# All tokens loaded behind the first weight chunk, gates and scores 13 steps sooner, and PSUM copies moved to ScalarE

## The edit

- The three loads of `x_all` go out behind chunk 0 instead of behind chunks 4, 5 and 6. Sums of squares stand at steps 1, 3 and 5 (before 8, 11, 14).
- The 12 transposes of `x_all_T` stand at steps 11, 13, ... 33 (before 20 to 52), the 16 gate products at steps 38 to 75 (before 58 to 96); the rows, scores, probabilities and y blocks follow 9 to 18 steps sooner.
- The copies of `x_all_T` out of PSUM are four `activation` of ScalarE for each group instead of one `tensor_tensor` of VectorE. The bias of the gates is added on ScalarE too.
- ScalarE evacuates both banks of every strip before `pb0`; VectorE keeps the second bank of later strips.
- Of the row operations, `a_row`, the exponents and `m_row` move from VectorE to GpSimd.
- `v_by_sequence` is made with `tensor_tensor` and a broadcast column instead of `tensor_scalar`.
- Chunks are cut by a function: the one that holds the state (`c_own`) stands alone, and the others may hold one step; the last six steps land one by one where they are second in a chunk, as in the last three chunks before.

```diff
-X_SQ, SQE = 8, 3
+X_SQ, SQE = 1, 2
-X_AT = [START[ID["k00"]] + (2 * b - 12 if b < 6 else 4 * (b - 6)) for b in range(len(XB))]
-GATES_AT = [START[ID["b"]] + (3 * k if k < 8 else 8 + 2 * k) for k in range(KD)]
+X_AT = [11 + 2 * b for b in range(len(XB))]
+GATES_AT = [38 + 5 * k // 2 for k in range(KD)]
-ROWS = GATES_END + 6
-AT = ROWS + 9
-SCORES_AT = [AT + 6 + 4 * k // 3 for k in range(KD)]
-PROBS = SCORES_AT[-1] + 2
-Y0, YE = PROBS + 8, 2
+AT = GATES_END + 18
+SCORES_AT = [AT + 8 + 3 * k // 2 for k in range(KD)]
+PROBS = SCORES_AT[-1] + 3
+Y0 = PROBS + 10
+Y_AT = [Y0 + 2 * k for k in range(KD + 1)]
+WHOLE = range(ID["pb0"])
@@ SyncE
             for n in range(len(CHUNKS)):
                 load(n)
-                if n in X_ALL_AFTER:
-                    k = X_ALL_AFTER.index(n)
-                    k0, nk = KEYS[k]
-                    sp.dma_start(xtok[0:nk, k], x_all[k0:k0 + nk, :]).then_inc(s_xall[k], 16)
+                if n == 0:
+                    for k, (k0, nk) in enumerate(KEYS):
+                        sp.dma_start(xtok[0:nk, k], x_all[k0:k0 + nk, :]).then_inc(s_xall[k], 16)
@@ GpSimd
+            pool.wait_ge(s_brow, 1)
+            g.tensor_tensor(arow[:], ig, brow[:], ALU.subtract).then_inc(s_arow, 1)
+            pool.wait_ge(s_mx, 1)
+            g.tensor_tensor(dec5[:], m0e[:], mx5[:], ALU.subtract).then_inc(s_row, 1)
...
-                        g.tensor_scalar(vblk[:, i], vtok[0:nk, 2], con[0:nk, K_GRP + i:K_GRP + i + 1], None,
+                        g.tensor_tensor(vblk[:, i], vtok[0:nk, 2],
+                                        con[0:nk, K_GRP + i:K_GRP + i + 1].to_broadcast([nk, DH + 1]),
                                         ALU.mult).then_inc(s_vb, 1)
@@ ScalarE
                 out, src = z84[0:m, i % 2, 0:n], SLOT[PLACE[i]][0:m, 0, 0:n]
+                if i in WHOLE:
+                    out, src = z84[0:m, i % 2], SLOT[PLACE[i]][0:m].rearrange("p b n -> p (b n)")
...
+            def x_all_T(b):
+                n, q = XB[b]
+                k0, nk = KEYS[n]
+                act.wait_ge(s_xtr, b + 1)
+                act.wait_ge(s_vec, 16)
+                if b == 0:
+                    act.wait_ge(s_sq, 4)
+                for k in range(4):
+                    ins = a.activation(xaT[:, 4 * q + k, k0:k0 + nk], M[b % 2][:, P * k:P * k + nk], ACT.Copy,
+                                       scale=vec[:, V_MIX + 4 * q + k:V_MIX + 4 * q + k + 1])
+                ins.then_inc(s_xaT, 1)
...
+                for b in range(len(XB)):
+                    if t == X_AT[b] + 3:
+                        x_all_T(b)
@@ VectorE
-            def x_all_T(b):
-                n, q = XB[b]
-                k0, nk = KEYS[n]
-                dve.wait_ge(s_xtr, b + 1)
-                src = M[b % 2].rearrange("p (k t) -> p k t", k=4)[:, :, 0:nk]
-                if b == 0:
-                    dve.wait_ge(s_sq, 4)
-                v.tensor_tensor(xaT[:, 4 * q:4 * q + 4, k0:k0 + nk], src,
-                                per_block(vec[:, V_MIX + 4 * q:V_MIX + 4 * q + 4], 4, nk), ALU.mult).then_inc(s_xaT, 1)
```

More of the change, by code:

```diff
@@ L143, with chunks @@
 LEAD = 2
[L144 to L152, removed]
+OWN_AT = START[ID["v"]]
+def chunks():
+    out, g, kv = [], 0, 0
+    while g < NSTEP:
+        while kv < NKV and KV_AT[kv] + LEAD < g + CHUNK:
+            out.append(("kv", kv, 0))
+            kv += 1
+        end = OWN_AT if g < OWN_AT else OWN_AT + DB if g == OWN_AT else NSTEP
+        n = min(CHUNK, end - g)
+        out.append(("own" if g == OWN_AT else "w", g, n))
+        g += n
+    return out
+CHUNKS = chunks()
+CHUNK_OF = {g: (n, g - g0) for n, (kind, g0, size) in enumerate(CHUNKS) if kind != "kv" for g in range(g0, g0 + size)}
+KV_CHUNK = [n for n, c in enumerate(CHUNKS) if c[0] == "kv"]
+SINGLE = [g for g in range(NSTEP - 6, NSTEP) if CHUNK_OF[g][1] > 0]
 RING = 8
@@ L266, in build @@
         r2_at = FOLD[FBANK[ID["wo1"]]][0:M2, HALF - 1:HALF]
+        samples = lambda r: r[:, TP:T].rearrange("p (b t) -> p b t", t=DS)
         ident = con[:, K_ID:K_ID + P]
@@ L286, in build @@
         landed = [sem(f"chunk_landed{s}") for s in range(RING)]
-        last_landed = [sem(f"second_step_landed{c}") for c in range(LAST)]
+        step_landed = {g: sem(f"step_landed{g - NSTEP}") for g in SINGLE}
         high_done, low_done, step_used = sem("high_done"), sem("low_done"), sem("step_used")
@@ L304, in build @@
                                                                "rows_ready", "row_exps_ready"))
+        s_lf, s_brow, s_arow, s_mx = (sem(n) for n in ("log_forget", "b_row_ready", "a_row_ready", "row_maxima"))
         s_q, s_qh, s_ql, s_qv = (sem(n) for n in ("q_T_ready", "q_high", "q_low", "q_products"))
@@ L342, in with_r1, with wait_evacuated @@
             return name in ("q", "u", "c", "b", "o") or name[0:2] in ("ga", "gb")
+        def wait_evacuated(engine, i, bank):
+            if bank == 0 or i in WHOLE:
+                engine.wait_ge(evac_a, i + 1)
+            else:
+                engine.wait_ge(evac_d, i + 1 - len(WHOLE))
         def rows_of(name):
             return Q2 if name == "v" else M2
-        X_ALL_AFTER = [4, 5, 6]
         Y_PARTS = [(0, KD // 2), (KD // 2, KD)]
@@ L355, in load @@
             def load(n):
-                kind, c = CHUNKS[n]
+                kind, g0, size = CHUNKS[n]
                 if n >= RING:
-                    old, o = CHUNKS[n - RING]
-                    if old == "w":
-                        sp.wait_ge(step_used, CHUNK * (o + 1))
+                    old, o, used = CHUNKS[n - RING]
+                    if old != "kv":
+                        sp.wait_ge(step_used, o + used)
                     else:
@@ L364, in load @@
                 to = raw[:, n % RING].rearrange("p c n -> p (c n)")
[L365 to L372, removed]
+                if kind == "w":
+                    row = g0 - (DB if g0 > OWN_AT else 0)
+                    src = w_stream[row * P:(row + size) * P, :].rearrange("(p c) n -> p (c n)", p=P)
+                    first = [g for g in range(g0, g0 + size + 1) if g == g0 + size or g in SINGLE][0] - g0
+                    sp.dma_start(to[:, 0:SW * first], src[:, 0:SW * first]).then_inc(landed[n % RING], 16)
+                    for k in range(first, size):
+                        sp.dma_start(raw[:, n % RING, k], src[:, SW * k:SW * (k + 1)]).then_inc(step_landed[g0 + k], 16)
+                elif kind == "own":
+                    sp.dma_start(to[:, 0:SW * size], c_own).then_inc(landed[n % RING], 16)
                 else:
-                    sp.dma_start(to[:, 0:KVK * KVW], kv_w[c]).then_inc(landed[n % RING], 16)
+                    sp.dma_start(to[:, 0:KVK * KVW], kv_w[g0]).then_inc(landed[n % RING], 16)
             sp.dma_start(xown[:], x_own).then_inc(s_xown, 16)
@@ L450, in _ @@
                 serial(g.tensor_tensor(zu[:], zu[:], zc[:], ALU.add))
+            pool.wait_ge(s_brow, 1)
+            g.tensor_tensor(arow[:], ig, brow[:], ALU.subtract).then_inc(s_arow, 1)
+            pool.wait_ge(s_mx, 1)
+            g.tensor_tensor(dec5[:], m0e[:], mx5[:], ALU.subtract).then_inc(s_row, 1)
+            g.tensor_tensor(e1[:, 0:TP], arow[:, 0:TP], mx5[:, 0:1].to_broadcast([HR, TP]), ALU.subtract).then_inc(s_row, 1)
+            g.tensor_tensor(samples(e1), samples(arow), mx5[:, 1:].unsqueeze(2).to_broadcast([HR, NB, DS]),
+                            ALU.subtract).then_inc(s_row, 1)
+            g.tensor_tensor(mo5[:, 0:1], mx5[:, 0:1], brow[:, TP - 1:TP], ALU.add).then_inc(s_row, 1)
+            g.tensor_tensor(mo5[:, 1:], mx5[:, 1:], brow[:, TP + DS - 1:T:DS], ALU.add).then_inc(s_row, 1)
+            pool.wait_ge(s_row, 5)
+            pool.dma_start(m_out, mo5[:]).then_inc(s_out, 16)
             pool.wait_ge(s_zb, 1)
@@ L457, in _ @@
             g.tensor_tensor(yb_hl[:, :, NT:M2], zb[:], yb_hl[:, :, 0:NT].bitcast(F32), ALU.subtract).then_inc(s_ybl, 1)
-            pool.wait_ge(s_row, 1)
-            pool.dma_start(m_out, mo5[:]).then_inc(s_out, 16)
             for b in range(YB):
@@ L559, in split @@
             def split(g):
-                n = CHUNK_OF[("w", g // CHUNK)]
-                if g % CHUNK == 0:
+                n, j = CHUNK_OF[g]
+                if j == 0:
                     act.wait_ge(landed[n % RING], 16 * (n // RING + 1))
-                elif n >= len(CHUNKS) - LAST:
-                    act.wait_ge(last_landed[n - len(CHUNKS)], 16)
+                elif g in SINGLE:
+                    act.wait_ge(step_landed[g], 16)
                 if g >= WR:
@@ L570, in split @@
                         c = slice(HALF * b, HALF * (b + 1))
-                        a.activation(wh[:, g % WR, c], raw[:, n % RING, g % CHUNK, c], ACT.Copy).then_inc(high_done, 1)
+                        a.activation(wh[:, g % WR, c], raw[:, n % RING, j, c], ACT.Copy).then_inc(high_done, 1)
                 else:
-                    a.activation(wh[:, g % WR], raw[:, n % RING, g % CHUNK], ACT.Copy).then_inc(high_done, 1)
```

(116 more changed lines are left out.)

## The program it belongs to

```python
def trunk_layer(x, lw, mlstm_fn, conv_fn):
    xn = rmsnorm(x, g_mix)
    z = xn @ w_in + b_in                     # w_in: 2048 x 11272
    zq, zk, zv, zi, zf, zo, zu, zc, zb, zga, zgb = jnp.split(z, _split_points(), axis=-1)
    ig = zi.transpose(0, 2, 1)
    lf = jax.nn.log_sigmoid(zf).transpose(0, 2, 1)
    h, m_state = mlstm_fn(q, k, v, ig, lf)   # cumsum of lf, running maxima, exp weights, scores, state update
    h_a = jax.nn.sigmoid(zo) * h
    conv_out, conv_state = conv_fn(zc * zu, w_conv)
    y_b = zb * conv_out
    merged = jax.nn.sigmoid(zga) * (h_a @ p_a) + jax.nn.sigmoid(zgb) * (y_b @ p_b)
    x = x + merged @ w_o
    u = jax.nn.relu(rmsnorm(x, g_ffn) @ w_up)
    x = x + (u * u) @ w_down
    return x, m_state, conv_state
```

## Baseline

| | |
|---|---|
| median of 3 runs | 828.12 us (826.25 to 828.15) |
| the profiled execution | 829.91 us, span 828.1 us (core 6, the slowest; the others 817.4 to 823.7) |
| granted TensorE clock, by core | 0.943 to 0.960 |
| TensorE busy | 712.3 us (86%) |
| VectorE busy | 660.6 us (80%) |
| ScalarE busy | 564.9 us (68%) |
| GpSimd busy | 89.4 us (11%) |
| DMA | 271.31 MB, mean 328 GB/s |
| chain of waits, by engine | TensorE 40%, DMA 36%, VectorE 9%, ScalarE 6%, issue 6%, GpSimd 2% |

### One profiled run, no edit

The page is one execution under the profiler, slowest core; times in us unless marked ns, Lnnn a source line. Parts: engine busy times, 40 slices in busy tenths (PEclk is TensorE's granted clock), DMA queues, the critical chain, the costliest instruction groups (busy, mean ns, idle before and its releaser), DMA issues.

```text
span 828.1 us, 12144 instructions; the slowest of 8 cores (817.4 to 828.1 us)
## 1 busy us (share of the span) xinstructions
PE 712.3 (86%) x3178; PEld 436.8 (53%) x3178; DVE 660.6 (80%) x683; ACT 564.9 (68%) x630; POOL 89.4 (11%) x85
## 2 busy tenths in 40 slices
PE   3688999998998999798889989889977787787786
PEld 1344766654665788464455545545534333353575
DVE  2669798888778999999787777778877777887876
ACT  4578686776776778477666666668756666676664
POOL 1001004000000131300000101117121000000000
PEclk9979699997898999799999999999999999999998
DMA  8999999999899899999999999999999999999993
GB/s 271 316 350 346 337 336 327 342 346 344 276 303 344 281 335 343 345 339 332 343 344 339 331 341 347 337 330 343 342 316 334 336 347 341 339 337 340 343 331 134
DMA packets 39181, 271.31 MB, mean 328 GB/s; under 512 B 4481, under 2 KB 5025, under 8 KB 6998
## 3 DMA queue, kind: packets, MB, share of 16 engines
q1 hardware_dynamic: 38168, 267.70, 95.6%
q0 software_dynamic: 480, 2.35, 0.8%
q10 hardware_dynamic: 472, 0.51, 0.3%
HBM read 268.98 MB, written 1.55 MB: 327 GB/s over the span
## 4 chain that ended last, share of the span: by engine, by line
PE 40%; DMA 36%; DVE 9%; ACT 6%; issue 6%; POOL 2%; SPq 1%; DVEq 0%; ACTq 0%; POOLq 0%
PE ps L1226 39%; DMA raw<-in_w_stream 34%; DVE w_low L827 7%; ACT w_high L573 5%; POOL v_by_sequence L517 2%; DMA raw<-in_kv_w 2%; PE ps L1337 1%; SPq L372 0%; ACT x_all_T L607 0%; SPq L382 0%; POOL merged L494 0%; DVE x_T L1072 0%; DVE z_c L1045 0%; ACT L676 0%; PE ps L1415 0%
## 5 line engine op out<-in xcount | busy, mean ns | idle before, releaser
L827 DVE TENSOR_TENSOR w_low<-raw,w_high 128x1024 fp32r<-128x1024 f32 x499 | 603.7, 1248 | 145.2 <-ACT w_high L573 140.1
L573 ACT ACTIVATE w_high<-raw 128x1024 fp32r<-128x1024 f32 x497 | 501.7, 1050 | 206.0 <-DMA raw<-in_w_stream 111.6
L1226 PE MATMUL ps<-w_high,x_own_high_low 128*84 128x512 f32 x544 | 194.7, 441 | 20.6 <-ACT w_high L573 19.3
L1226 PE MATMUL ps<-w_low,x_own_high_low 128*84 128x512 f32 x544 | 185.1, 423 | 22.2 <-DVE w_low L827 20.9
L1226 PEld LDWEIGHTS ps<-w_low,x_own_high_low 128*84 128x84 f32 x544 | 80.9, 162 | 95.7 <-issue 69.9
L1226 PEld LDWEIGHTS ps<-w_high,x_own_high_low 128*84 128x84 f32 x544 | 80.4, 162 | 74.2 <-issue 51.5
L1226 PE MATMUL ps<-w_low,u_high_low 128*84 128x512 f32 (+1 forms) x320 | 87.1, 369 | 31.9 <-DVE w_low L827 31.4
L1226 PE MATMUL ps<-w_high,u_high_low 128*84 128x512 f32 (+1 forms) x320 | 85.4, 364 | 5.5 <-ACT w_high L573 5.2
L1226 PEld LDWEIGHTS ps<-w_low,u_high_low 128*84 128x84 f32 x320 | 41.6, 153 | 72.7 <-issue 70.7
L1226 PEld LDWEIGHTS ps<-consts,strip_rows 84*128 84x128 f32 (+1 forms) x544 | 70.1, 202 | 4.8 <-issue 1.0
L1226 PE MATMUL ps<-consts,strip_rows 84*128 84x42 f32 (+1 forms) x544 | 68.1, 288 | 0.2 <-ACT strip_rows L590 0.2
(11 more groups left out here) (263 smaller groups left out, 442.0 us busy)
## 6 DMA issues: line engine op xcount, KB each, us to landing
raw<-in_w_stream SPq DMA_DIRECT2D x245, 1024.0 KB, 16.7
raw<-in_kv_w SPq DMA_DIRECT2D x8, 384.0 KB, 13.3
raw<-in_w_stream SPq DMA_DIRECT2D x6, 512.0 KB, 18.8
x_tok<-in_x_all SPq DMA_DIRECT2D x2, 1024.0 KB, 25.2
C_state<-in_c_state POOLq DMA_DIRECT2D x1, 1032.0 KB, 12.7
c_sample_out<-C_state POOLq DMA_DIRECT2D x1, 1032.0 KB, 13.1
raw<-in_c_own SPq DMA_DIRECT2D x1, 1024.0 KB, 9.0
x_tok<-in_x_all SPq DMA_DIRECT2D x1, 640.0 KB, 33.4
```

The lines of the kernel that those rows point to most:

```text
L573: a.activation(wh[:, g % WR], raw[:, n % RING, g % CHUNK], ACT.Copy).then_inc(high_done, 1)
L827: v.tensor_tensor(wl[:, n % RING, g % CHUNK, c], raw[:, n % RING, g % CHUNK, c], wh[:, g % WR, c].bitcast(F32), ALU.subtract).then_inc(low ...
L1226: return nc.tensor.matmul(out, lhsT, rhs, start=start, stop=stop, skip_group_check=True)
```

## On the chip

The edit cost 1.1% of the run time.

The changed kernel is slower: 836.32 us (median of 4 runs, 835.01 to 838.16) against 827.2 us (826.25 to 828.15) for the kernel before, a ratio of 1.0106 with a 95% interval of 1.0083 to 1.0129. The profiled execution took 835.28 us, its slowest core a span of 833.5 us (core 7), the others 827.9 to 832.1.

A forecast was written before the change was run, and what follows sets the result against it. The weight stream was taken to bound most of the span, with transfers 7.4 us behind between 200 and 280 us. Somewhat over half of that back gave 828.1 - 4.6 = 823.5 us, range 817 to 832 us.

The forecast's parts named there:

- ScalarE, whose share of busy time is the smaller, takes the work: ScalarE, busy 68% to 80%, takes 48 copies of x_all_T, about 13 us, and perhaps 10 us of wider evacuations.
- the other side: Steps 11 to 36: ScalarE late, TensorE idles, clock drops, ring of chunks fills before step 75; 833 us, slower 0.23.
- somewhat over half of the 7.4 us comes back: Transfers fall behind by 7.4 us between 200 and 280 us; the change was to win 4.6 us of it.
- relief of VectorE is a gain: VectorE, on which TensorE idles at 200 to 280 us, loses copies (7.4 us), evacuations (12 us) and most exponent rows.
- the early load only reorders a start that the transfers bound: At the start, loading the tokens early only changes the order of transfers that bound it; no gain or loss counted.
- packing the stages loses part of the recovery: From step 11 on, transposes, gates and scores in fewer steps lose part of the recovery between stages; no separate size.
- the products of `v_by_sequence` on GpSimd count nothing: Eight products on GpSimd stand in the chain of waits, but transfers do not fall behind there; nothing counted.

## Review

### Why the prediction was wrong

**The main cause.** The change was forecast to win 4.6 us and lost 9. The cause is that the 12 groups of copies that bring the transposed tokens (`x_all_T`) out of PSUM were put on ScalarE in the very steps (11 to 36 of the weight stream) into which they were also packed, in 22 steps instead of 32. With the copies alone put back on VectorE the changed kernel took 825.47 us, a ratio of 0.9986 to the kernel before, where the whole change had 1.0106. Neither half does this by itself: with the copies and wide evacuations on ScalarE at the old step numbers the ratio was 1.0006, with the new step numbers, the early token load and all work on its old engines 1.0049.

**Step "ScalarE, whose share of busy time is the smaller, takes the work": failed.** The forecast put the load of 13 us on ScalarE at no cost, because the engine is busy for 68% of the span; but that is an average. The size of the copies had been estimated well (13 us; measured 13.1), that of the wider evacuations too high (10 us; measured 7). What failed is that ScalarE has no such room in those steps. VectorE makes one `w_low` for each step, and from that of step 11 to that of step 36 ScalarE had 26 us of roundings to `w_high`, 11 of copies (ten of the 12 groups), 6 of token scaling and some 3 of evacuations. With overlaps counted once that is 42.2 us of work for 25 steps, which the transfers deliver in 38.5 us at the 1.54 us for a step that 340 GB/s gives. The stage took 47.6 us in the changed kernel and 40.9 us with the copies on VectorE. From step 16 to step 36 ScalarE was busy for 35.0 of 38.5 us in the changed kernel; with the copies on VectorE for 26.7 of 31.2 us, with less scaling for 31.2 of 32.0, with idle activations in place of the copies for 36.1 of 37.0 (busy time of the records, medians of the cores). The prediction held these terms, but only in its sentence on the other side, with a chance of 0.23 for slower, and gave 833 us there; measured were 836.3.

**What else the loss hangs on.** Idle activations on ScalarE, with the real copies on VectorE, gave 830.49 us (1.0036), and the stream was 5.8 us later at step 36 than without them. So the load alone accounts for about 0.42 of the loss in time, an estimate with wide margins, since each ratio is known to 0.002; by the delay of the last `w_low` it is 0.6. Leaving 5 us of token scaling out of ScalarE, with the copies as they are, gave 826.5 us (ratio 0.9981); that is no test of the load alone, since it also took away a wait of TensorE for the scaled tokens (2.7 us). In the changed kernel TensorE waited for the late copies too, 8.8 us between 40 and 120 us. That wait without the overload costs nothing, since it was still 6.4 us in the kernel with less scaling.

The granted clock has a part. In the changed kernel TensorE was busy for 6.1 of 10 us between 50 and 60 us (the slowest core), and then each of the eight cores stood at 1.2 GHz instead of 2.4 for 3.4 to 10.2 us between 58 and 80 us (mean granted clock 0.76 to 0.91 from 60 to 80 us). With the copies on VectorE, with the idle activations and with less scaling it was 1.00 there on all cores. Its price looks small: the core with 3.4 us at the lower level reached step 36 at 87.8 us, the four with 10.2 us at 89.6 to 90.1, so that I estimate some 2 us. The mean over the whole span hides this (0.927 to 0.967 in the changed kernel, 0.943 to 0.960 before). How load, wait and clock together come to the full 10 us, and whether it matters that the copies stood three steps behind the transposes instead of one, is not settled.

**Step "somewhat over half of the 7.4 us comes back": failed.** The shortfall of the transfers between 240 and 280 us did shrink (342 and 315 GB/s for 308 and 299), as forecast, but little of it could be had as time. With the copies back on VectorE, where it is closed (333 and 335 GB/s), the kernel is at most a little faster than before: 0.14% (interval -0.01% to 0.30%), 1.2 us. There `w_low` of step 100 begins 7.5 us later than before (185.6 for 178.1) and that of step 200 2.3 us sooner, so that much of what is gained after 200 us had been lost sooner; and of the 2.3 us only 0.2 are left at the last step (medians of the cores). Where the lead goes after step 200 was not followed.

**Step "relief of VectorE is a gain": failed alone, a little of it right.** Moving the copies and the evacuations off VectorE at the old step numbers changed nothing (1.0006, 0.998 to 1.0032). With the new step numbers, the version with the wide evacuations and the exponent rows off VectorE is faster (0.9986) than the one with everything on its old engines (1.0049). In the latter TensorE was idle for 4.4 of 10 us where VectorE worked off the rows, the granted clock then fell to 0.59 and the transfers to 241 GB/s. The two also differ in how the weights are cut into chunks and in the `v_by_sequence` products on GpSimd; which of all this does it was not taken apart.

**Step "the early load only reorders a start that the transfers bound": right.** With it alone the ratio was 1.0005; 7.7 us late at step 8, 0.9 us at step 16.

**Step "packing the stages loses part of the recovery": right in kind, too small.** With the early token load and nothing else it cost 0.5%, 4 us.

**Step "the products of `v_by_sequence` on GpSimd count nothing": open.** They went from 2.38 to 1.38 us each (median); this was not tried alone.

**How the rows were read.** The prediction took the DMA's busy share for the measure of the stream. In the changed kernel's new shortfall, 80 to 120 us, the share says 0.96 and 0.98, the rate 311 and 313 GB/s for 342 and 334 before. The GB/s column is the one to add up.

The Trainium skill, Perfetto Trace Analysis, section "Optimizing Scalar/DVE Operations", says that moving some work from VectorE to ScalarE may make sense where VectorE is saturated, and that grouping into larger operations can help on an engine that is. VectorE was near its limit here (with the copies on it, 29.4 of 31.2 us from step 16 to 36), and still the move lost: one instruction of 0.68 us became four of together 1.13 us, on an engine that had 4.5 of those 31.2 us free and was given 11 us of copies. The Trainium skill, ScalarE: Activation LUTs, section "What ACT_TABLE_LOAD costs", gives about 280 ns and 0.833 ns for each element for an activation with one pointer operand, and an overlap of about 93 ns between neighbours. By these figures 128 elements take an estimated 387 ns and a row of four 1.27 us. The idle activations out of SBUF agree, with a median of 386 ns and 1.26 us for a row; of the real copies out of PSUM one agrees, with a median of 378 ns, while a row of four took less, 1.13 us.

### What to carry to other kernels

When work is moved to the idler engine, add up that engine's instructions over the steps of the stage where they land, and compare the sum with the time of those steps in the bound of the whole; a share of the span does not tell it. A move and a compression of the same stage are two changes: here one was free and the other cost 0.5%, and both together 1.1%. Where one wide instruction becomes four narrow ones, the move can cost more than it relieves (1.13 us for 0.68 here).

### What the runs showed of the hardware

- Idle time of TensorE was followed by a lower granted clock in the next stretch: 5.62 of 10 us busy at 160 to 170 us, then a mean of 0.59 of the full clock (between its levels of 1.2 and 2.4 GHz) with TensorE busy throughout, in the kernel with the new step numbers and the early token load; 6.13 of 10 us busy at 50 to 60 us, then 0.57, in the changed kernel.
- The DMA engines' busy share stood at 0.98 to 1.00 at rates between 313 and 345 GB/s.
- Four activations of 128x128 in a row took 1.13 us out of PSUM and 1.26 us out of SBUF.
- On GpSimd, an 80x129 product with a column took 2.38 us as `tensor_scalar` and 1.38 us as `tensor_tensor` with the column broadcast (medians of 8).
